# Scores times tokens times value weights in place of values of all tokens, in a diffusion layer on 8 cores

## The chip, the cores and the metric

The kernel runs on all 8 cores of one Trainium2 chip. Each core computes 64 of the 512 latent tokens on its own: nothing is exchanged, so what all tokens need is computed on every core. The metric is the time of the slowest core in microseconds (us), median of several runs.

## The reference, cut to what matters

One layer: norm and modulation, one input projection into seven groups of 1024 columns, a gated MLP branch (A) and a bidirectional gated linear recurrence (B), an output projection, then a squared-ReLU MLP and a last norm. All is float32.

```python
h_lat = modulate(rms_norm(x, norm1_gain), sh1, sc1)      # 512 tokens x 2048
h_ctx = modulate(rms_norm(ctx, norm1_gain), csh1, csc1)  # 256 context tokens
lat = split(h_lat @ w_in)   # u, v, q, i, f_fwd, f_bwd, g: 1024 columns each
cx  = split(h_ctx @ w_in)
a_lat = gmlp_group(u, v, w_s, b_s, v_gain)
# per head of B, in each direction, over context and then latent tokens:
f = lb + (1 - lb) * sigmoid(z);  k = 1 - f;  b = cumsum(log f)
out_t = sum over s <= t of (sum_k q_tk k_sk exp(b_tk - b_sk)) * v_s   # v = group i
y = rms_norm(out_fwd + out_bwd, o_gain) * silu(g)
x = x + g1 * (concat(a_lat, y) @ w_out)
x = x + g2 * (square(relu(h2 @ w_ff1)) @ w_ff2)
return rms_norm(x, final_gain)
```

Heads 0 to 3 of B scan the latent tokens in raster order, heads 4 to 7 column by column of the 8 x 64 grid. The six modulation vectors come from silu(c) @ w_ada; the first two are needed before anything else, the other four only in the output part.

## The kernel before

**Units.** Weights come in units of 512 KB (128 partitions x 1024 float32), numbered in the order in which TensorE uses them. SyncE's queue issues all loads, in one order written out by hand; each load waits for its slot. Up to the output projection the units go through a ring of 5 slots (`RAW1`), so unit u waits for `unit_used` of u-5. From unit `U_OUT` on, a second ring of 37 slots (`RAW2`) lies over memory of the first part: 5 slots over the ada ring, free once all 128 ada sums are done, and the others free as the last gate units are used.

**First stage.** 64 tiles of the first third of w_ada (ada1) pass through 8 slots; TensorE multiplies them with silu(c) (L1068) in four chunks. Each chunk gives the modulation of 4 k tiles (128 of 2048 rows) of tokens, which VectorE and ScalarE scale and split into fp32r parts `h_hi` and `h_lo` (L701, L706). TensorE then runs the value projection of all 768 tokens for heads 0 to 3 over these k tiles (`values`, L1093 to L1095): 18 matmuls of 512 columns per k tile (6 token blocks, three products of high and low parts), in six banks, accumulated over 16 k tiles.

**Second stage.** First the group v of branch A for 128 tokens (L1231), then `own` groups for the core's own 64 tokens: q, g, q, g, u, u (L1119), turned by `turn_own`. In between, head by head, the gates of all tokens, forward and backward, two units each (`gate_units`, L1262 to L1264). A unit with gate or value weights is split: ScalarE makes `hi` (L458), GpSimd makes `lo` (L428). Gates in banks are turned into decays by ScalarE (`gate`, L526, L530), VectorE makes keys and queries (`prep_raster`, `prep_column`), then the scores in seven levels (`meet`, `grow`, `scores`, `merge`: one level is VectorE, TensorE, VectorE), then `far_scores`. `outputs` multiplies scores with values, `turn_out` turns a head's result. The levels of a head lie between the gate matmuls of the next head, at places written in `STEP_AT`. The values of heads 4 to 7 (`U_I2`) come as one block after head 3 and share banks with the gates.

**Ada sums.** The other two thirds of w_ada come as 128 tiles (`in_w_adat`) through 3 slots; VectorE sums each with one instruction (L728). `ADA_PLAN` says after which of VectorE's steps a tile is summed and behind which unit SyncE queues its load (`ADA_BEHIND` = 2 units later).

**Third stage.** Output projection (32 units), residual, first MLP matrix (128 units), second (128 units), all for 64 tokens, one unit per four matmul records (L1119, `own_pair`); each bank of results is copied by ScalarE (L558) and turned by TensorE (`turn_group`, L1306).

## Time and profile before

| what | value |
|---|---|
| median of 3 runs | 1153.35 us (1150.75 to 1155.44) |
| profiled execution, its time | 1146.75 us |
| its span (slowest core, 7) | 1144.6 us |
| spans of the 8 cores | 1123.4 to 1144.6 us |
| busy, share of the span | PE 83%, DVE 40%, ACT 17%, POOL 14% |
| moved by the core's DMA | 321.67 MB, mean 281 GB/s |

PE is TensorE's matmuls, PEld its weight loads, DVE VectorE, ACT ScalarE, POOL GpSimd, SPq SyncE's queue. A float32 matmul is recorded as two records; an fp32r matmul is one. The time of an execution lies about 2 us over the span.

### The profile page before, as it was taken

To read this page: it belongs to the slowest core of one execution; us is meant where nothing else is said; L and a number is where in the kernel's file an instruction comes from. 1 tells how busy PE (TensorE), PEld (TensorE's weight loads), DVE (VectorE), ACT (ScalarE), POOL (GpSimd) and SP (SyncE) were. 2 spreads that over 40 slices of the span, in tenths; PEclk is the share of its full clock that TensorE was granted. 3 is DMA by queue.
4 is the path that set the end of the run, shared out by engine and by line. 5 is a ranking of instruction groups with operands and counts; after the bars stand their busy time and mean duration, and the time that the engine had idled before them with its cause. 6 is when DMAs were issued, how large, how long until landed. Compare 5 with 4: busy or idle time off the path is not lost.

```text
span 1144.6 us, 11567 instructions; the slowest of 8 cores (1123.4 to 1144.6 us)
## 1 busy us (share of the span) xinstructions
PE 952.1 (83%) x4448; PEld 538.6 (47%) x4448; DVE 457.6 (40%) x1136; ACT 199.2 (17%) x311; POOL 157.3 (14%) x100
## 2 busy tenths in 40 slices
PE   0678889989898999979989899989987776777775
PEld 0135446356576677767768678553322121112121
DVE  4443333233848686746797963730000000000001
ACT  5122222021322233112113221210110000000000
POOL 0013222022122233302313210000000000000000
PEclk9989999999898989989989999999999999999999
DMA  9999977997667763888948489999999999999996
GB/s 281 291 273 281 291 222 228 321 297 267 226 239 248 262 225 130 286 264 259 316 160 270 136 269 316 324 331 342 326 331 340 324 339 334 327 337 333 328 342 228
DMA packets 97286, 321.67 MB, mean 281 GB/s; under 512 B 11728, under 2 KB 11856, under 8 KB 96464
## 3 DMA queue, kind: packets, MB, share of 16 engines
q1 hardware_dynamic: 97232, 320.94, 85.1%
q8 instruction: 35, 0.57, 0.2%
q14 instruction: 19, 0.16, 0.0%
HBM read 320.38 MB, written 0.52 MB: 280 GB/s over the span
## 4 chain that ended last, share of the span: by engine, by line
DMA 46%; PE 32%; DVE 12%; SPq 4%; issue 4%; ACT 1%; POOL 0%; DVEq 0%
DMA raw<-in_w_stream 21%; DMA ada_w<-in_w_adat 11%; PE bank L1119 10%; DMA ada_w<-in_w_ada 7%; DMA raw_work<-in_w_stream 5%; DVE ada_w L728 4%; SPq L389 3%; PE bank L1262 3%; PE bank L1263 3%; PE bank L1264 3%; PE bank L1231 2%; DMA raw<-in_w_gates 2%; PE bank L1093 2%; PE bank L1094 2%; PE bank L1095 2%
## 5 line engine op out<-in xcount | busy, mean ns | idle before, releaser
L428 POOL TENSOR_TENSOR lo<-raw,hi 128x512 fp32r<-128x512 f32 x96 | 157.1, 1658 | 531.6 <-ACT hi L458 531.4
L728 DVE SCALAR_TENSOR_TENSOR ada_w<-ada_w,c_row 128x1024 f32<-128x1024 f32 x128 | 174.3, 1371 | 129.6 <-DMA ada_w<-in_w_adat 128.7
L1262 PE MATMUL bank<-h_hi,hi 128*128 128x512 f32 x448 | 169.4, 378 | 8.2 <-POOL lo L428 7.9
L1263 PE MATMUL bank<-h_lo,hi 128*128 128x512 f32 x448 | 160.1, 357 | 0.0
L1119 PE MATMUL bank<-raw,hid 128*64 128x512 f32 x452 | 121.7, 624 | 46.2 <-DMA raw<-in_w_stream 46.0
L1264 PE MATMUL bank<-h_hi,lo 128*128 128x512 f32 x448 | 159.6, 356 | 0.0
L1119 PE MATMUL bank<-raw,xs 128*64 128x512 f32 x432 | 106.6, 617 | 17.4 <-DMA raw<-in_w_stream 14.4
L1262 PEld LDWEIGHTS bank<-h_hi,hi 128*128 128x128 f32 x448 | 88.3, 197 | 47.9 <-POOL lo L428 19.8
L458 ACT ACTIVATE hi<-raw 128x1024 fp32r<-128x1024 f32 x48 | 50.7, 1056 | 298.3 <-DMA raw<-in_w_gates 185.3
L1068 PE MATMUL bank<-ada_w,cs_wide 128*32 128x512 f32 x256 | 53.7, 654 | 53.8 <-DMA ada_w<-in_w_ada 53.8
L1263 PEld LDWEIGHTS bank<-h_lo,hi 128*128 128x128 f32 x448 | 88.7, 198 | 11.1
L1264 PEld LDWEIGHTS bank<-h_hi,lo 128*128 128x128 f32 x448 | 88.2, 197 | 12.1
L1119 PEld LDWEIGHTS bank<-raw,hid 128*64 128x64 f32 x452 | 23.3, 136 | 139.7 <-DMA raw<-in_w_stream 137.2
L1093 PE MATMUL bank<-hi,h_hi 128*128 128x512 f32 x192 | 80.3, 418 | 2.9 <-DVE h_lo L706 2.5
L1006 DVE SCALAR_TENSOR_TENSOR x<-bank,mod,x 128x64 f32<-128x64 f32 x16 | 3.4, 277 | 191.4 <-PE bank L1306 191.4
L1094 PE MATMUL bank<-lo,h_hi 128*128 128x512 f32 x192 | 76.8, 400 | 0.0
L1095 PE MATMUL bank<-hi,h_lo 128*128 128x512 f32 x192 | 76.6, 399 | 0.0
L1016 DVE TENSOR_TENSOR hid<-squares 128x256 f32<-128x256 f32 x16 | 6.8, 426 | 161.8 <-ACT squares L565 161.8
L1119 PEld LDWEIGHTS bank<-raw,xs 128*64 128x64 f32 x432 | 27.3, 139 | 84.9 <-DMA raw<-in_w_stream 48.6
L558 ACT ACTIVATE turn_in<-bank 128x512 f32<-128x512 f32 x24 | 14.3, 597 | 259.8 <-PE bank L1119 259.8
L1119 PE MATMUL bank<-raw,chunk 128*64 128x512 f32 x192 | 50.2, 615 | 4.6 <-DMA raw<-in_w_stream 3.6
L1068 PEld LDWEIGHTS bank<-ada_w,cs_wide 128*32 128x32 f32 x256 | 8.8, 112 | 89.7 <-DMA ada_w<-in_w_ada 47.7
(179 smaller groups left out, 941.1 us busy)
## 6 DMA issues: line engine op xcount, KB each, us to landing
raw<-in_w_stream SPq DMA_DIRECT2D x328, 512.0 KB, 18.4
ada_w<-in_w_adat SPq DMA_DIRECT2D x128, 512.0 KB, 5.8
ada_w<-in_w_ada SPq DMA_DIRECT2D x64, 512.0 KB, 11.2
raw_work<-in_w_stream SPq DMA_DIRECT2D x40, 512.0 KB, 18.9
raw<-in_w_gates SPq DMA_DIRECT2D x32, 512.0 KB, 6.8
x_all<-in_xt SPq DMA_DIRECT2D x4, 1536.0 KB, 17.2
chunk<-in_chunk_t SPq DMA_DIRECT2D x1, 1024.0 KB, 25.4
c_row<-in_c_row SPq DMA_DIRECT2D x1, 1024.0 KB, 6.9
```

The source lines that it names most:

```text
L389: sp.dma_start(ada1_w[:, n % ADA1_SLOTS, :, 0:width], src).then_inc(ada1_landed[n % ADA1_SLOTS], 16)
L428: pool.tensor_tensor(lo_of(u)[:, half], raw_of(u)[:, half], hi_of(u)[:, half].bitcast(F32), ALU.subtract).then_inc(lo_done, 1)
L458: act.activation(hi_of(u), raw_of(u), ACT.Copy).then_inc(hi_done, 1)
L728: dve.scalar_tensor_tensor(w, w, 1.0, c_row[:, half], ALU.mult, ALU.mult, accum_out=sums[:, n:n + 1]).then_inc(ada_summed, 1)
L1068: mm = pe.matmul(bank[6][32 * a:32 * a + 32, 0:CHUNKS[j] * P], cs_wide[:, k], ada1_w[:, n % ADA1_SLOTS, g, 0:CHUNKS[j] * P], start=(k < 2) ...
L1093: pe.matmul(bank[b][:], xh, wh, start=(kt == 0), stop=False)
L1094: pe.matmul(bank[b][:], xh, wl, start=False, stop=False)
L1095: mm = pe.matmul(bank[b][:], xl, wh, start=False, stop=(kt == KT - 1))
L1119: mm = pe.matmul(dst[half * OWN:(half + 1) * OWN, :], src[:, 2 * i + half, 0:OWN], raw_of(u)[:, half * HALF:(half + 1) * HALF], start=firs ...
L1262: pe.matmul(dst, wh, h_hi[:, kt, t], start=(kt == 0), stop=False)
L1263: pe.matmul(dst, wh, h_lo[:, kt, t], start=False, stop=False)
L1264: mm = pe.matmul(dst, wl, h_hi[:, kt, t], start=False, stop=(kt == KT - 1))
```

## The change

- No values of all tokens. Scores of a head stay in s_hi and s_lo (fp32r parts, `keep_scores`, `keep_rest`). After all heads a values stage of 16 units (`U_VALUES`, the group i) begins: `turn_tokens` transposes a k tile of h_hi and h_lo (12 transposes of 128x128), `keep_turned` copies it back; `mix_tokens` multiplies the turned tokens with the scores of four heads (18 matmuls of 256 columns); `take_values` multiplies the result with the value weights (4 fp32 matmuls of 64 columns). This runs over 16 k tiles for heads 0 to 3 and again for 4 to 7.
- The gates of heads 0 and 1 take the place of the values in the first stage (`pair_tile`).
- v of branch A becomes two own groups, between q and q; scores of the own row are added to the far scores through SEL_T. Norm and gate of the head outputs are done for four heads at once.
- ada1 tiles are laid out so that a tile is contiguous: one row of 4 KB per partition instead of two of 2 KB.
- The second ring has 42 slots: 3 free after the last split unit, 2 (keys) after the last far scores, 5 after all ada sums, 24 over the tokens (6 after each 4 k tiles of the second pass), 3 over s_lo, 5 over the first ring.
- `ADA_PLAN`: 96 tiles with the heads, 32 in the values stage.

Units before: values (8), v (16), q (8), heads 0 to 3 (40), values (8), heads 4 to 7 (32). After: pairs (8), q (8), heads 2 and 3 (28), heads 4 to 7 (44), own units left over (8), values (16). Both add up to 112. VectorE's and SyncE's orders are in the diff, cut:

```diff
+RAW1, HI1 = 5, 3
+ADA_BEHIND = 2
+OWN_GROUPS = [("q", 0), ("v", 0), ("v", 1), ("q", 1), ("g", 0), ("g", 1), ("u", 0), ("u", 1)]
+def stream_order():
+    own = [("own", n, i) for n in range(len(OWN_GROUPS)) for i in range(8)]
+    order = [("pair", i) for i in range(8)] + own[:8]
+    own = own[8:]
+    for h in range(2, HEADS):
+        count, places = (14, (2, 5, 9, 12)) if h < RASTER_HEADS else (11, (1, 4, 7, 9))
...
+STEP_AT[0] = [(_f[0], 1), (_f[0], 3), (_f[0], 5), (_f[0], 7), (_f[1], 1), (_f[1], 3), (_f[1], 5), (_f[1], 7)]
+STEP_AT[1] = [(_b[0], 5), (_b[0], 7), (_b[1], 1), (_b[1], 3), (_b[1], 5), (_b[1], 7), (gate_at(3, 0, 0), 0), (gate_at(3, 0, 0), 2)]
+for _h in range(2, HEADS - 1):
+    _b = [gate_at(_h + 1, 1, 0), gate_at(_h + 1, 1, 1)]
+    STEP_AT[_h] = [(_b[0], 1), (_b[0], 3), (_b[0], 5), (_b[0], 7), (_b[1], 1), (_b[1], 3), (_b[1], 5)]
...
+STEP_AT[7] = [(U_VALUES + _kt // 2, _kt % 2) for _kt in (4, 5, 6, 7, 8, 9, 10, 12)]
...
+    _before, _prep, _level, _end = {
+        0: (0, 0, (0, 0, 0, 0, 0, 0, 0), 2), 1: (0, 2, (1, 1, 1, 1, 1, 1, 1), 1),
+        2: (4, 2, (1, 1, 1, 1, 1, 2, 2), 1), 3: (4, 2, (1, 1, 1, 1, 1, 2, 2), 1),
+        7: (2, 1, (1, 1, 1, 1, 1, 1, 1), 0)}.get(_h, (4, 1, (1, 1, 1, 1, 1, 1, 2), 1))
     ADA_PLAN.append((("before", _h), _before, _at[0][0] - 4))
...
+for _i in range(8):
+    ADA_PLAN.append((("values", _i), 4, max(U_VALUES + _i, STEP_AT[7][S_FAR][0])))
...
+        PAIR_BANKS = ((B_F, B_B, B_CB), (B_CF, B_OUT, B_SCORE))
...
+            def wait_slot(what):
+                if what[0] == "hi":
+                    sp.wait_ge(unit_used, LAST_SPLIT + 1)
+                elif what[0] == "keys":
+                    sp.wait_ge(far_done, HEADS)
+                elif what[0] == "ada":
+                    sp.wait_ge(ada_summed, 2 * ADA_COLUMNS)
+                elif what[0] == "h":
+                    sp.wait_ge(mixed_tokens, KT + 4 * what[1] + 4)
...
-                src = w_ada[k * P:(k + 1) * P, 0:2 * D].rearrange("p (s c) -> p s c", s=2)[:, :, c:c + width]
+                sp.dma_start(ada1_w[:, n % ADA1_SLOTS], w_ada1[n].rearrange("p (s c) -> p s c", s=2)).then_inc(ada1_landed[n % ADA1_SLOTS], 16)
...
+            for u in range(8, U_VALUES + 8):
                 load_unit(u)
+                if u == 8 + 4:
+                    sp.wait_ge(ada1_cols, len(CHUNKS))
+                    sp.dma_start(c_row[:].rearrange("p a b -> p (a b)"), c_row_in.partition_broadcast(P)).then_inc(c_row_landed, 16)
...
+                if u == U_VALUES - 1:
+                    for ahead in range(U_OUT, U_OUT + HI1):
+                        load_unit(ahead)
+                ada_after(u)
+            for u in range(U_VALUES + 8, U_VALUES + 8 + ADA_BEHIND):
+                ada_after(u)
+            ahead = U_OUT + HI1
+            for u in range(U_VALUES + 8, U_OUT):
+                load_unit(u)
+                if u == U_VALUES + 9:
+                    for _ in range(7):
+                        load_unit(ahead)
+                        ahead += 1
+                elif u % 2 == 1 and u > U_VALUES + 9:
+                    for _ in range(6):
...
+            keep_turned(0)
+            for kt in range(KT):
+                if kt + 1 < KT:
+                    keep_turned(kt + 1)
+                keep_mixed(kt)
+                if kt == 13:
+                    keep_scores(HEADS - 1)
...
+            keep_rest(HEADS - 1)
+            for i in range(8):
+                ada(("values", i))
+            for g in range(2):
+                heads_gated(g)
+                heads_scaled(g)
...
+            def pair_tile(u, kt, heads):
+                for h in heads:
+                    fwd, bwd, bwd_ctx = PAIR_BANKS[h]
+                    for d, parts in ((0, [(fwd[:], slice(0, CTX + NEAR_ROWS * GRID_W))]), (1, [(bwd[:], slice(CTX, TOK)), (bwd_ctx[:, 0:CTX], slice(0, CTX))])):
...
+                if i == 0 and h == 0:
                     pe.wait_ge(own_out, 1)
+                    pe.wait_ge(gate_ready, 4)
...
+            def turn_tokens(kt):
+                    pe.wait_ge(turns_kept, kt)
+                for part in range(2):
+                    for b in range(6):
+                        mm = pe.transpose(dst, hl[:, part, kt, b * P:(b + 1) * P].bitcast(F32), IDENT)
...
+            def mix_tokens(g, kt):
+                for b in range(6):
+                    hh, hlow = (hl[:, part, kt, b * P:(b + 1) * P] for part in range(2))
+                    pe.matmul(dst, hh, s_hi[:, g, b], start=(b == 0), stop=False)
+                    pe.matmul(dst, hh, s_lo[:, g, b], start=False, stop=False)
+                    mm = pe.matmul(dst, hlow, s_hi[:, g, b], start=False, stop=(b == 5))
...
+            def take_values(g, kt):
+                n, u = KT * g + kt, U_VALUES + 8 * g + kt // 2
+                wait_unit(u)
+                pe.wait_ge(mixed_kept, n + 1)
+                for c in range(4):
+                    mm = pe.matmul(O_BANKS[g][:, c * OWN:(c + 1) * OWN], w, p_sb[:, n % 2, c * OWN:(c + 1) * OWN], start=(kt == 0 and c == 0), stop=(kt == KT - 1), skip_group_check=True)
...
+            for kt in range(KT):
+                if kt + 1 < KT:
+                    turn_tokens(kt + 1)
+                at(U_VALUES + kt // 2, kt % 2)
+                mix_tokens(0, kt)
+                if kt:
+                    take_values(0, kt - 1)
+            for kt in range(KT):
+                mix_tokens(1, kt)
+                if kt == 0:
+                    take_values(0, KT - 1)
+                else:
+                    take_values(1, kt - 1)
```

## Rows read from the trace of the kernel before

**Rows 1.** The page's header, and GB/s in 40 slices of the span.
```profile
span 1144.6 us, 11567 instructions; the slowest of 8 cores (1123.4 to 1144.6 us)
...
GB/s 281 291 273 281 291 222 228 321 297 267 226 239 248 262 225 130 286 264 259 316 160 270 136 269 316 324 331 342 326 331 340 324 339 334 327 337 333 328 342 228
```

**Rows 2.** Stretches: busy us and count by engine, clock, DMA share, GB/s.
```profile
5.00:60.00 55.00, 19.77 (x64) 3.08 (x64) 24.81 (x22) 18.49 (x22) 0.00 (x0) 0.97 0.98 298
...
237.00:440.00 203.00, 184.92 (x896) 137.34 (x897) 132.33 (x350) 53.10 (x73) 52.94 (x37) 0.92 0.71 246
...
514.00:715.00 201.00, 187.38 (x1066) 152.20 (x1066) 148.11 (x366) 44.51 (x66) 45.63 (x30) 0.97 0.74 246
...
800.00:1100.00 300.00, 230.70 (x977) 63.88 (x973) 9.81 (x29) 16.17 (x33) 0.00 (x0) 0.99 1.00 333
```

**Rows 3.** Waits of SyncE's queue: us in total, times, longest.
```profile
SPq L393 <- DVE ada_w L728: 269.9, 85, 18.9
```

**Rows 4.** TensorE in order of time: start, us, instruction (start to start is the pace).
```profile
561.77 0.39 PE L1264 MATMUL bank<-h_hi,lo 128*128 128x512 f32 x1
...
562.00 0.28 PE L1262 MATMUL bank<-h_hi,hi 128*128 128x256 f32 x1
...
562.11 0.28 PE L1263 MATMUL bank<-h_lo,hi 128*128 128x256 f32 x1
...
434.57 1.52 PE L1184 MATMUL bank<-v,far_sb 128*64 128x128 f32 x12
...
761.95 3.79 PE L1306 MATMUL bank<-const,turn_in 128*128 128x64 f32 x32
```

**Rows 5.** First and last ada1 tile: TensorE at the first, the chain at the last.
```profile
32.67 3.14 PE L1068 MATMUL bank<-ada_w,cs_wide 128*32 128x512 f32 x8 [32.67 <-DMA ada_w<-in_w_ada]
...
148.53 12.67 DMA ada_w<-in_w_ada
```

**Rows 6.** VectorE's prep of a raster head and the next one's; ScalarE's gates.
```profile
343.81 0.42 DVE L776 TENSOR_TENSOR keys<-gates,const 128x256 f32<-128x256 f32 x1
...
352.16 0.23 DVE L800 TENSOR_TENSOR k_meet<-kq 128x64 f32<-128x64 f32 x1
...
354.34 1.28 ACT L526 ACT_TABLE_LOAD   x1
...
356.26 0.81 ACT L530 ACTIVATE gates<-gates,lb,oml 128x512 f32<-128x512 f32 x1
...
394.44 0.42 DVE L776 TENSOR_TENSOR keys<-gates,const 128x256 f32<-128x256 f32 x1
```

**Rows 7.** TensorE behind an idle time: the pace of 512 columns.
```profile
301.01 0.48 PE L1152 MATMUL bank<-q_t,k_meet 128*64 128x64 f32 x2 [3.15 <-DVE k_meet L800]
...
302.01 0.63 PE L1263 MATMUL bank<-h_lo,hi 128*128 128x512 f32 x1
302.44 0.63 PE L1264 MATMUL bank<-h_hi,lo 128*128 128x512 f32 x1
...
300.00:310.00 10.00, 8.99 (x37) 7.33 (x38) 9.65 (x45) 2.69 (x3) 0.00 (x0) 0.68 0.41 137
```

**Rows 8.** VectorE in column heads: prep, its end, two levels, the next prep.
```profile
567.37 0.69 DVE L763 TENSOR_TENSOR gates<-gates,const 128x512 f32<-128x512 f32 x1
...
579.40 0.68 DVE L839 TENSOR_TENSOR keys<-keys 128x512 f32<-128x512 f32 x1
...
596.18 1.22 DVE L728 SCALAR_TENSOR_TENSOR ada_w<-ada_w,c_row 128x1024 f32<-128x1024 f32 x1
...
599.38 1.21 DVE L728 SCALAR_TENSOR_TENSOR ada_w<-ada_w,c_row 128x1024 f32<-128x1024 f32 x1
...
620.86 0.69 DVE L763 TENSOR_TENSOR gates<-gates,const 128x512 f32<-128x512 f32 x1
```

**Rows 9.** SyncE's queue: a run of ada tiles with nothing between.
```profile
477.98 22.85 SPq L393 DMA_DIRECT2D ada_w<-in_w_adat  x11
```

**Rows 10.** TensorE's last unit; the span ends at 1144.6.
```profile
1134.23 1.08 PE L1119 MATMUL bank<-raw,hid 128*64 128x512 f32 x4 [0.19 <-DMA raw<-in_w_stream]
```

## Prediction: what the change does to the time

> **What bounds the kernel now.** I read four views, in this order. The page's header and slices come first [rows 1]: a span of 1144.6 us, TensorE busy in 83% of it, and a last third in which the DMA line stands at 324 to 342 GB/s with every queue full. The table by stretches [rows 2] turns that into stages. Up to 160 us the transfers run at 273 to 298 GB/s while TensorE waits for ada tiles [rows 1, 2]. In the head stages, 237 to 440 and 514 to 715 us, TensorE is busy over 90%, but the transfers run at only 246 GB/s. From about 715 us on they run at 333 GB/s without a pause, and TensorE only follows. So the end is set by bytes: one unit of 512 KB costs 0.524 MB / 333 GB/s = 1.575 us, and each microsecond in which SyncE's queue is blocked before about 700 us comes back at the end. The page has 321.67 MB; at 333 GB/s that is 966 us, so 178 us of transfer time are lost, most of them while SyncE waits: 269.9 us for a slot of ada_w that VectorE must free [rows 3]. This is the view to keep in mind: the change cuts TensorE work, and TensorE is not what the last 430 us wait for.
>
> **TensorE work, part by part.** A 512-column fp32r matmul is issued every 0.229 us, a 256-column one every 0.115 us [rows 4]. The values of all tokens were 576 matmuls of 512 columns, half in the first stage and half after head 3: 66 us each. Removed behind the first stage: these 66 us, the `outputs` and `turn_out` of eight heads (12 records in 1.52 us in a raster head [rows 4]; with the rest about 2 us a head, 16 us), and the gates of heads 0 and 1, which move forward: per raster head 96 matmuls of 512 columns and 48 more of 512 plus 48 of 256 give 27.5 us, two heads 55 us (by k tile 12 x 0.229 + 6 x 0.115 = 3.44 us where the values took 18 x 0.229 = 4.12 us). Added: 576 matmuls of 256 columns in `mix_tokens`, 66 us; 128 fp32 matmuls with 64 columns in `take_values`, same shape as turn_group, 32 records in 3.79 us [rows 4], so 16 matmuls in 3.8 us and 4 in about 1.0 us, 32 times, 32 us; and 192 transposes. The trace has no transpose of 128x128. From below, one record of 128 moving columns costs 0.12 us (L1184, 12 in 1.52); from above, two records, 0.24 us. The single record of the old turn_out speaks for one, and I take 0.13 us, 1.56 us for 12, 25 us in all (range 23 to 46). Behind the first stage TensorE so loses 66 + 16 + 55 = 137 us and gains 66 + 32 + 25 = 123 us: **net 14 us**, against the 132 us of the values alone.
>
> **First stage.** The ada1 tiles are laid out so that a partition reads one row of 4 KB where it read two of 2 KB. Stretches of 2 KB rows show 273 to 298 GB/s, those of 4 KB rows 333 [rows 1, 2]. Tiles landed from 32.7 to 161.2 us [rows 5]; taking 298 as what 2 KB rows give at full share, 128 us x (1 - 298/333) = 13 us are gained (range 0 to 20, the latter from 285 as the rate before). The last four k tiles cost 4 x 3.44 instead of 4 x 4.12, 3 us. So the stage ends at 188 - 13 - 3 = 172 us. In sentences of its own: the Trainium skill, DMA: Bandwidth & Descriptors, Specifications, puts line rate at transfers of 512 B or more, by which both layouts would be equal; the sum would then be 13 us longer. The stretches disagree with it, though what else ran in them differs too.
>
> **From there to the first score, 37 us.** SyncE's queue holds units 8 to 11 by then; 12, c_row, ws and bs (1.5 MB together, they wait for ada1_cols), and 13 to 18 follow at 1.6 us each, so unit 18 lands 18 us after the stage's end. Then ScalarE's hi (1.06), keep_own (0.6), the turn (1.0), own_result (0.4): q is there at 21. Prep of a raster head takes 343.81 to 352.39, 8.6 us, and 1.5 more to prep_done [rows 6]. Scores of head 0 now also wait for gate_ready 4, since head 1's gates lie in the score bank, and gates of head 1 wait for prep_done of head 0: 2.7 us with a table load, 2.6 without [rows 6]. 21 + 10.1 + 5.3 = 37 us. TensorE stands idle for 17 of them with the ring full behind it, so SyncE is blocked too. After an idle of 3.15 us before L1152 the issue step is 0.43 us, where it was 0.23 [rows 4, 7], and the stretch's granted clock is 0.68: the lower level, 1.2 GHz. I charge 3.4 us to each such stall.
>
> **Heads.** Before, raster heads followed each other every 51 us (prep at 343.8 and 394.4 [rows 6]) and column heads every 53.5 us (567.4 and 620.9 [rows 8]); with 40 and 46.6 us of TensorE work, the rest is stalls and clock. In the column case VectorE is the chain: prep 12.7 us to the first score, levels of 3.2 us with one ada sum each [rows 8], then a burst of ada sums, each behind its transfer (11 issues in 22.85 us, 2.1 us each [rows 9]). After: heads 0 and 1 run their levels beside head 2's gates and 14 value units of 1.77 us; summed by instruction this takes 85 us to head 2's first score, at 122 us. Then head 3 at 173 (a raster head with 16 ada tiles, two units' wait), head 4 at 222, 5 at 273.5, 6 at 327: 51, 49, 51.5 and 53.5 us apart, much as before. The "before" ada tiles of a head are queued two units ahead of its scores, now behind both last gate units of the head before, so the chain 10.7 us (four sums) + 12.7 us (prep) starts about 29 us after the previous first score; it and the 47.5 us of TensorE work meet. Head 6's levels take 26 us, nine own units at the transfers' pace 12.5 us: the values stage begins **365.5 us** after the first stage, at 537 us. Bounds: 339 us with TensorE never waiting, 385 with 302 us of work behind the first score times 1.15, the excess of column heads (53.5 / 46.6).
>
> **Values stage, where I expect the time to go.** A k tile of the first pass costs 1.56 + 2.07 + 1.0 + 0.15 = 4.8 us; ScalarE's four copies (0.6 us each for 512 columns, as the pass between table load and L530 [rows 6]) fit beside. Head 7's scores sit at k tiles 4 to 10, its far scores at 12; with 8.3 us for them far_done comes at 4 + 12 x 4.8 + 8.3 = 70 us and, since keep_scores stands behind keep_mixed(13) on ScalarE, keep_rest is done at 80 us. Only now does VectorE start its last 32 ada sums. SyncE's queue is in order, and it has all 32 of these transfers **in front of** unit U_VALUES+8, with three slots for them. Tile 99 goes at 82 us, tile 127 follows 28 x 2.1 = 59 us later: SyncE is free at **141 us**. TensorE, done with the first pass at about 93 us, waits some 50 us for unit U_VALUES+8. Until 141 us only 7 units and some 42 ada tiles move, 77 us of transfers in 141. The 42 slots don't help here: three can be filled early, all others stand behind the ada tiles in the queue.
>
> **The end.** At 141 us there are 8 value units, 285 of the 288 later units and x_own to load: 294 x 1.575 = 463 us, with nothing in the way, as the second pass frees 6 slots per 12 us of work. Behind the last unit comes the same tail, 1134.2 to 1144.6, 10.4 us [rows 1, 10]. Span: 172 + 365.5 + 141 + 463 + 10.4 = 1152 us. The profiled execution had 1144.6 of span and 1146.75 of time, the median is 1153.35: (1152 + 2.2) x 1153.35 / 1146.75 = **1161 us**.
>
> **Rivals.** *The TensorE saving gets through* (faster): the head stages run at their TensorE work (339 instead of 365.5) and the first stage gains 20 us instead of 13. The busy shares over 0.9 speak for it; the periods of 51 and 53.5 us against 40 and 46.6 of work speak against. 1152 - 26.5 - 7 = 1118.5 of span, 1127 us. *The transposes are dear*: two records each, 1.3 us more per k tile up to tile 13, 18 us, so 1179 us, chance 0.09. Its stronger form is a low clock: with the clock at 1.2 GHz for the first pass its 13 tiles ahead of the far scores take twice 4.6 us, 60 us more, 1221 us, chance 0.04. In the trace the level fell only after idle time. In a sentence of its own: the Trainium skill, TensorE: Matmul & The Clock Gate, Part 4, says that transpose mode does not count as busy for the clock in the same way and measures some 275 ns for one in a kernel; no transpose in a row stands in this trace. *The heads stretch* as the raster ones did (15% over work, 385): 1181 us. *Not what it says*: that no values of all tokens saves TensorE work hardly holds by the sum above (14 us); this is part of my forecast, not a case beside it. *The 4 KB rows bring nothing*: 13 us later, 1174 us.
>
> **How the numbers follow.** Forecast (SyncE's queue behind 32 ada tiles eats the saving): 0.45, spread some 12 us to either side. Saving gets through, wholly or half: 0.27. Dear transposes or a low clock: 0.13. Stretched heads: 0.10. Rows of 4 KB without effect: 0.05. A measurement here tells 0.5% from no change, so faster means under 1147.6 and slower over 1159.1. Faster: 0.23 of the second case and 0.04 of the first, 0.27. Same: 0.17 of the first and 0.04 of the second, 0.21. Slower: the rest, 0.52. The range takes in most of the faster case and the 18 to 20 us of the dear ones: 1130 to 1192 us.
>
> **What the profile after would show.** Right: a first stage that ends near 172 us with over 310 GB/s; one TensorE gap of about 17 us before the first score of head 0; periods of about 50 us between heads; in the values stage a run of some 28 issues of ada tiles 2.1 us apart, a TensorE gap of about 50 us with `DMA raw` or its wait as releaser, and 230 to 260 GB/s in it; then 333 GB/s to the end. Wrong: the values stage starting before 515 us, ada sums done before far_done of head 7, k tiles of over 6 us (transposes), or a final stretch in which TensorE, not DMA, comes last.

## The result, and the profile after

| | kernel before | kernel after |
|---|---|---|
| median of the runs, us | 1152.05 (1149.26 to 1155.44) | 1189.86 (1187.30 to 1191.43) |
| profiled execution, its span on the slowest core, us | 1144.6 | 1189.7 |
| granted clock, mean by core | 0.954 to 0.969 | 0.918 to 0.939 |

The ratio is 1.034, with a 95% interval of 1.0311 to 1.037: the change makes the kernel 38 us slower. The forecast was 1161 us, 0.7% over the 1153.35 us that it started from. The sign was right and the size was not: 1190 us lies at the upper end of the range of 1130 to 1192, but the loss is five times the one that was forecast.

The page's header, its GB/s in 40 slices and the engines' shares of the chain that ended last (core 0):

```profile
span 1189.7 us, 12308 instructions; the slowest of 8 cores (1167.7 to 1189.7 us)
...
PE 940.2 (79%) x4800; PEld 554.3 (47%) x4800; DVE 440.7 (37%) x1132; ACT 204.3 (17%) x340; POOL 100.2 (8%) x68
...
GB/s 290 337 329 328 294 121 158 177 271 235 266 235 264 215 229 213 199 240 209 290 143 61 276 242 336 314 330 333 330 326 339 334 324 335 340 325 336 339 323 231
...
DMA 47%; PE 39%; DVE 10%; issue 1%; SPq 1%; ACT 1%; POOL 0%; DVEq 0%; ACTq 0%
```

The first five slices are faster than those in [rows 1] and the last third is as fast. What the kernel after loses, it loses between slice 6 and slice 24. The byte total is the same (321.80 MB, 966 us at 333 GB/s), so the lost transfer time has gone from 178 us to 224.

The table of stretches: length, busy us and count of PE, PEld, DVE, ACT, POOL, then clock, DMA share and GB/s. The rows answer to [rows 2].

```profile
5.00:60.00 55.00, 21.10 (x79) 4.28 (x80) 28.19 (x29) 20.83 (x25) 3.11 (x3) 1.00 1.00 327
60.00:160.00 100.00, 92.90 (x472) 53.94 (x469) 45.48 (x88) 29.84 (x55) 32.32 (x14) 0.95 0.87 285
160.00:200.00 40.00, 24.41 (x85) 11.92 (x83) 7.78 (x18) 8.59 (x11) 2.49 (x2) 0.83 0.65 197
...
600.00:650.00 50.00, 50.00 (x444) 50.00 (x443) 19.13 (x66) 20.09 (x42) 0.00 (x0) 1.00 0.32 103
650.00:700.00 50.00, 11.72 (x101) 11.52 (x98) 30.40 (x50) 3.50 (x8) 0.00 (x0) 0.64 0.73 241
...
800.00:1100.00 300.00, 234.36 (x990) 69.11 (x989) 12.96 (x36) 18.04 (x37) 0.00 (x0) 0.97 1.00 332
```

Two rows carry the story of the values stage. From 600 to 650 us TensorE is full, at full clock, and the transfers stand at 103 GB/s. From 650 to 700 us TensorE is nearly idle while VectorE sums the last tiles, 30 us of work in 50.

TensorE's longest waits, then SyncE's (us in total, times, longest), and SyncE's queue at the end of the values stage (start, us, what, count). The second fence answers to [rows 3], the third to [rows 9].

```profile
PE bank L1182 <- DMA ring<-in_w_stream: 76.3, 150, 3.1
PE bank L1346 <- DMA raw<-in_w_stream: 54.1, 1, 54.1
PE bank L1127 <- DMA ada_w<-in_w_ada: 41.1, 20, 31.0
```

```profile
SPq L416 <- DVE ada_w L786: 277.7, 84, 16.8
...
SPq L407 <- PE bank L1334: 28.8, 4, 8.6
```

```profile
618.26 90.80 SPq L416 DMA_DIRECT2D ada_w<-in_w_adat  x33
709.10 0.91 SPq L407 DMA_DIRECT2D raw<-in_w_stream  x2
```

The picture that was predicted is there: 33 tiles in one run of SyncE's queue, unit U_VALUES+8 behind them at 709.1, and one TensorE wait of 54.1 us (about 50 predicted). What was missed lies ahead of it. The times of core 0, each stage counted from the end of the one ahead; a head is dated by its first score:

| step | predicted us | measured us | difference |
|---|---|---|---|
| first stage ends | 172 | 166.2 | -5.8 |
| to head 0's first score | 37 | 37.6 | +0.6 |
| to head 2's | 85 | 88.0 | +3.0 |
| head 2 to 3 | 51 | 64.9 | +13.9 |
| head 3 to 4 | 49 | 51.8 | +2.8 |
| head 4 to 5 | 51.5 | 60.9 | +9.3 |
| head 5 to 6 | 53.5 | 60.2 | +6.7 |
| head 6 to the values stage | 38.5 | 44.8 | +6.3 |
| to SyncE free of tiles | 141 | 134.7 | -6.3 |
| to the end of the span | 473.4 | 480.6 | +7.2 |

The differences add to 37.7 us, the whole distance between the predicted span of 1152 and 1189.7. The rows from head 0's first score to the values stage are 42.6 us of it. Core 0 is the slowest core; over all eight the periods from head 2 to head 6 are 64.9, 53.6, 59.2 and 59.3 us in the mean, and head 7's first score comes at 579 to 600 us (600 on core 0), so the picture is the same and its size some us smaller.

The stretches of three of these periods, in the columns of before (heads 2 to 3, 4 to 5, 5 to 6):

```profile
291.80:356.70 64.90, 56.99 (x287) 43.73 (x287) 47.37 (x127) 16.57 (x22) 12.46 (x10) 0.89 0.71 237
408.50:469.35 60.85, 52.63 (x293) 42.02 (x293) 44.09 (x119) 12.40 (x18) 10.31 (x8) 0.91 0.69 237
469.35:529.57 60.22, 56.24 (x292) 45.10 (x292) 44.67 (x120) 12.51 (x18) 10.36 (x8) 0.86 0.63 213
```

Each has 4 to 8 us of idle TensorE and a clock of 0.86 to 0.91. The one with the lowest clock has the least idle time in it, but starts right behind a wait of 5.68 us. The idle time has names. TensorE in order of time (start, us, instruction, and in brackets the idle time before it and its releaser); the first two are gate units, the third is head 5's first score:

```profile
307.66 0.50 PE L1284 MATMUL bank<-hl,hi 128*128 128x512 f32 x1 [1.81 <-POOL lo L467]
325.38 0.50 PE L1284 MATMUL bank<-hl,hi 128*128 128x512 f32 x1 [4.32 <-POOL lo L467]
...
469.35 0.91 PE L1206 MATMUL bank<-q_t,keys 128*128 128x64 f32 x3 [5.68 <-DVE keys L890]
```

Why head 5's keys came late stands in SyncE's queue, and then in the chain of waits (start, us, what; pieces under 0.1 us are left out at each "..."):

```profile
437.60 0.43 SPq L416 DMA_DIRECT2D ada_w<-in_w_adat  x1
438.38 0.33 SPq L407 DMA_DIRECT2D raw<-in_w_gates  x1
439.11 0.52 SPq L407 DMA_DIRECT2D raw<-in_w_stream  x1
439.67 12.47 SPq L416 DMA_DIRECT2D ada_w<-in_w_adat  x4
452.19 0.44 SPq L407 DMA_DIRECT2D raw<-in_w_stream  x1
```

```profile
439.11 0.52 SPq L407
...
439.67 9.92 DMA ada_w<-in_w_adat
...
449.61 2.18 DVE ada_w L786 x2
451.81 3.63 DMA ada_w<-in_w_adat
...
455.60 1.02 issue
...
456.70 0.60 DVE gates L814
```

The tiles that stand ahead of head 5's preparation are queued behind a gate unit and a stream unit. VectorE, with nothing else to do, waits for them and starts the preparation at 456.7, 17.6 us after the stream unit went. My term for this was 10.7 us, four sums with their transfers always ahead. The whole period adds up from this chain: 30.6 us from head 4's first score to that unit, 17.6 us, and 12.7 us of preparation give 60.9, where the prediction has 29, 10.7 and 12.7 us, 52.4.

### The profile page after: what moved, and what is told of

Read it like the earlier page. It is cut to its first block, busy times and chain, and to the rows that moved or that the text cites. A ratio compares the mean times of both kernels' runs of the same rounds, so it can differ in the third digit from the quotient of the medians.

```text
span 1189.7 us, 12308 instructions; the slowest of 8 cores (1167.7 to 1189.7 us)
## 1 busy us (share of the span) xinstructions
PE 940.2 (79%) x4800; PEld 554.3 (47%) x4800; DVE 440.7 (37%) x1132; ACT 204.3 (17%) x340; POOL 100.2 (8%) x68
## 2 busy tenths in 40 slices
DMA packets 89098, 321.80 MB, mean 270 GB/s; under 512 B 11728, under 2 KB 11856, under 8 KB 88272
## 4 chain that ended last, share of the span: by engine, by line
DMA 47%; PE 39%; DVE 10%; issue 1%; SPq 1%; ACT 1%; POOL 0%; DVEq 0%; ACTq 0%
DMA ring<-in_w_stream 27%; DMA ada_w<-in_w_adat 9%; PE bank L1182 8%; DMA ada_w<-in_w_ada 8%; PE bank L1284 4%; PE bank L1285 3%; PE bank L1286 3%; DVE ada_w L786 3%; DMA raw<-in_w_stream 2%; PE bank L1346 2%; PE bank L1127 2%; PE bank L1206 2%; PE bank L1332 2%; PE bank L1316 2%; PE bank L1333 2%; PE bank L1334 2%
## 5 line engine op out<-in xcount | busy, mean ns | idle before, releaser
L786 DVE SCALAR_TENSOR_TENSOR ada_w<-ada_w,c_row 128x1024 f32<-128x1024 f32 x128 | 159.1, 1253 | 117.1 <-DMA ada_w<-in_w_adat 116.4
L1182 PE MATMUL bank<-ring,hid 128*64 128x512 f32 x512 | 138.0, 629 | 51.6 <-DMA ring<-in_w_stream 51.6
L1182 PE MATMUL bank<-ring,xs 128*64 128x512 f32 x512 | 130.0, 627 | 28.0 <-DMA ring<-in_w_stream 24.7
L1284 PE MATMUL bank<-hl,hi 128*128 128x512 f32 x352 | 139.2, 395 | 12.4 <-POOL lo L467 12.4
L467 POOL TENSOR_TENSOR lo<-raw,hi 128x512 fp32r<-128x512 f32 x64 | 100.0, 1582 | 435.6 <-ACT hi L497 435.6
L1285 PE MATMUL bank<-hl,hi 128*128 128x512 f32 x352 | 129.4, 368 | 0.0
L1286 PE MATMUL bank<-hl,lo 128*128 128x512 f32 x352 | 128.8, 366 | 0.0
L1284 PEld LDWEIGHTS bank<-hl,hi 128*128 128x128 f32 x352 | 72.8, 207 | 39.8 <-POOL lo L467 17.9
L1285 PEld LDWEIGHTS bank<-hl,hi 128*128 128x128 f32 x352 | 73.1, 208 | 10.1 <-issue 1.5
L1286 PEld LDWEIGHTS bank<-hl,lo 128*128 128x128 f32 x352 | 73.1, 208 | 9.6
L1346 PE MATMUL bank<-p_sb,raw 128*128 128x64 f32 x256 | 33.1, 274 | 54.1 <-DMA raw<-in_w_stream 54.1
L1182 PE MATMUL bank<-raw,chunk 128*64 128x512 f32 x192 | 51.3, 649 | 13.6 <-DMA raw<-in_w_stream 13.6
L1332 PE MATMUL bank<-s_hi,hl 128*128 128x256 f32 x192 | 58.6, 305 | 0.0
L1346 PEld LDWEIGHTS bank<-p_sb,raw 128*128 128x128 f32 x256 | 32.4, 198 | 54.3 <-DMA raw<-in_w_stream 54.3
L1334 PE MATMUL bank<-s_hi,hl 128*128 128x256 f32 x192 | 55.7, 290 | 0.0
```

What stands on the lines that cost most here:

```text
L467: pool.tensor_tensor(lo_of(u)[:, half], raw_of(u)[:, half], hi_of(u)[:, half].bitcast(F32), ALU.subtract).then_inc(lo_done, 1)
L786: dve.scalar_tensor_tensor(w, w, 1.0, c_row[:, half], ALU.mult, ALU.mult, accum_out=sums[:, n:n + 1]).then_inc(ada_summed, 1)
L1182: mm = pe.matmul(dst[half * OWN:(half + 1) * OWN, :], src[:, 2 * i + half, 0:OWN], raw_of(u)[:, half * HALF:(half + 1) * HALF], start=firs ...
L1284: pe.matmul(dst, wh, h_hi[:, kt, t], start=(kt == 0), stop=False)
L1285: pe.matmul(dst, wh, h_lo[:, kt, t], start=False, stop=False)
L1286: mm = pe.matmul(dst, wl, h_hi[:, kt, t], start=False, stop=(kt == KT - 1))
```

## Experiments

Ratios are to the kernel before, measured beside each run on the same chip. The kernel after has 1.034, so 0.01 is about 11.5 us. The median of the kernel before was 1148.8 us on the chip of e1 to e4, 1163.9 on that of e5 to e8, 1151.1 on that of e9 to e12 and 1161.7 on that of e13 and e14. "Sooner" and "later" are therefore worked out from the ratios, times 1152 us; times in us, and the expectations in us, don't compare across chips as they stand. Head periods are read from core 0 unless told. Lines of code that are left out are marked "...".

### The 4 KB rows alone, and undone (e1, e2)

```diff
-                c, width = CHUNK_AT[j] * P, CHUNKS[j] * P
-                src = w_ada[k * P:(k + 1) * P, 0:2 * D].rearrange("p (s c) -> p s c", s=2)[:, :, c:c + width]
-                sp.dma_start(ada1_w[:, n % ADA1_SLOTS, :, 0:width], src).then_inc(ada1_landed[n % ADA1_SLOTS], 16)
+                sp.dma_start(ada1_w[:, n % ADA1_SLOTS], w_ada[n].rearrange("p (s c) -> p s c", s=2)).then_inc(ada1_landed[n % ADA1_SLOTS], 16)
...
+def ada1_tiles(w):
...
+    return w.reshape(KT, P, 2, n, D // n).transpose(3, 0, 1, 2, 4).reshape(n * KT, P, 2 * D // n)
```

> The kernel before with one part of the change alone: the 32 tiles of the first conditioning stage lie contiguous in memory, so a partition's row of a tile is 4 KB and not 2 KB. Theory (the first stage is bound by transfers, and the longer rows are what made it shorter): the stretch from 5 to 60 us goes from 298 GB/s to about 327, as it did in the kernel after, the first stage ends 13 to 20 us sooner, and nothing behind it waits for anything else, so the end comes as much sooner: 1132 to 1139 us beside 1152. Rival (the shorter first stage of the kernel after comes from the gates that moved and from what is queued, the rows do nothing): 1150 to 1154 us.

> The kernel after with this one part undone: the 32 tiles of the first stage are read in 2 KB rows again. Theory: the first stage ends 13 to 20 us later and the whole is shifted by that, 1203 to 1210 us beside 1190. Rival (the stages behind the first have slack that takes the delay up, or rows don't matter): 1188 to 1194 us.

Both change all 64 tiles of ada1 (the expectations say 32). The kernel before with 4 KB rows: 1139.92 us, ratio 0.990 (0.9864 to 0.9935), 11.6 us faster. The kernel after without them: 1209.29 us, ratio 1.051 (1.046 to 1.0561), some 19 us slower than the kernel after. The first 60 us of each on its slowest core, first e1, then e2:

```profile
5.00:60.00 55.00, 21.56 (x80) 4.33 (x80) 28.97 (x27) 21.15 (x25) 3.91 (x3) 0.98 0.99 329
```

```profile
5.00:60.00 55.00, 17.64 (x58) 3.27 (x60) 25.13 (x26) 18.81 (x23) 0.00 (x0) 1.00 0.94 284
```

The rate follows the layout in both kernels: 329 and 327 GB/s with 4 KB rows, 298 and 284 with 2 KB. The edit changes two things at once, the length of a row and where the rows lie: in the new layout a tile is one block of memory, in the old one its rows stand apart in w_ada. No run separates them, so what is shown is the worth of the layout, 12 to 19 us. It is the part of the change that pays. The rest of it, without them, costs 59 us.

### Value units ahead of the last tiles (e3)

```diff
-            for u in range(U_VALUES + 8, U_VALUES + 8 + ADA_BEHIND):
-                ada_after(u)
+            for u in range(U_VALUES + 8, U_VALUES + 11):
+                load_unit(u)
+            amid = {97 + 3: U_VALUES + 11, 97 + 5: U_VALUES + 12, 97 + 9: U_VALUES + 13, 97 + 12: U_VALUES + 14, 97 + 16: U_VALUES + 15}
+            for m, at in enumerate(ADA_UNIT):
+                if at + ADA_BEHIND >= U_VALUES + 8:
+                    load_ada(m)
+                    if m in amid:
+                        load_unit(amid[m])
             ahead = U_OUT + HI1
...
+            for _ in range(7 + 6 + 6 + 6):
+                load_unit(ahead)
+                ahead += 1
```

> The kernel after with another order of transfers between the last head and the values stage: the weight units of the values stage are queued ahead of, and among, the last 32 conditioning tiles instead of behind them; all the transfers are still made, each as often. Theory (the stretch is bound by VectorE's conditioning sums and by the transfers they hold back, so TensorE's gap of 54 us is cover and not loss): the gap goes, the last pass of the values stage comes some 50 us sooner, but the end moves only by what the bytes that now fill the held stretch are worth, 13 to 16 us: 1174 to 1177 us. Rival (TensorE's gap is itself the loss): the end moves by the gap, to 1136 to 1145 us.

1187.09 us, ratio 1.032 (1.0269 to 1.0372): 2 us from the kernel after, within both intervals. TensorE's waits on the slowest core:

```profile
PE bank L1181 <- DMA ring<-in_w_stream: 113.2, 201, 13.5
...
PE bank L1181 <- DMA raw<-in_w_stream: 13.5, 6, 6.4
```

The wait of 54.1 us is gone, and the waits for ring units have grown from 76.3 to 113.2 us. TensorE runs through its second pass sooner and then waits for the output stage's weights. So TensorE's largest single gap was cover. Not even my 13 to 16 us came: on core 0 SyncE was done with the tiles 74 us after head 7's far scores (628.5 to 702.6) where it took 68.3 us before (640.8 to 709.1), as the units now share the stretch with the tiles and each tile waits longer.

### Tiles ahead of the preparation queued sooner (e4)

```diff
-    ADA_PLAN.append((("before", _h), _before, _at[0][0] - 4))
+    ADA_PLAN.append((("before", _h), _before, _at[0][0] - 7))
...
-    ADA_PLAN.append((("end", _h), _end, _at[S_FAR][0]))
+    ADA_PLAN.append((("end", _h), _end, _at[S_FAR][0] - 1))
```

> The kernel after with the conditioning tiles of each head's first summing block queued three units sooner, and the tile of its last block one unit sooner; same bytes, same sums. Theory (each head's preparation waits for tiles that are queued behind unit transfers, 19 us from the last gate unit to the preparation where 10.7 was counted): the periods of heads 3 to 6 go from about 60 us to about 54, VectorE's idle rows on conditioning tiles shrink to under 2 us, and the end comes 25 to 30 us sooner: 1160 to 1165 us. Rival (TensorE's added work or its lower clock sets the heads' pace): the periods stay within 1 us and the end at 1187 to 1192 us.

1196.24 us, ratio 1.040 (1.0351 to 1.0453): no gain. VectorE's wait for tiles did fall, from 116.4 to 80.0 us on the slowest cores, but the periods from head 4 to 6 went only from 60.9 and 60.2 to 57.9 and 56.4, by some 1.6 us each in the mean of the eight cores, and the one from head 6 to head 7 grew from 65.6 to 70.0 in that mean. SyncE's queue and the chain of waits of core 0 show what is late now:

```profile
431.86 9.40 SPq L416 DMA_DIRECT2D ada_w<-in_w_adat  x5
441.30 0.43 SPq L407 DMA_DIRECT2D raw<-in_w_stream  x1
441.77 0.43 SPq L407 DMA_DIRECT2D raw<-in_w_gates  x1
```

```profile
434.86 4.79 DMA ada_w<-in_w_adat
...
439.67 1.24 DVE ada_w L786 x2
440.93 0.33 SPq L416
...
441.30 0.43 SPq L407
...
441.77 7.47 DMA raw<-in_w_gates
```

The fifth tile has no slot until a sum ends at 440.9, and the gate unit stands behind it. The queue is served in order, so whichever of tile and unit is put first, the other is late. My theory that an earlier place repairs it fell here. What stayed was the theory that VectorE's sums, three slots and one queue make one chain.

### Sixteen tiles left out in the heads (e5)

```diff
-        2: (4, 2, (1, 1, 1, 1, 1, 2, 2), 1), 3: (4, 2, (1, 1, 1, 1, 1, 2, 2), 1),
-        7: (2, 1, (1, 1, 1, 1, 1, 1, 1), 0)}.get(_h, (4, 1, (1, 1, 1, 1, 1, 1, 2), 1))
+        2: (4, 2, (1, 1, 1, 1, 1, 2, 2), 1), 3: (0, 2, (1, 1, 1, 1, 1, 2, 2), 1),
+        7: (2, 1, (1, 1, 1, 1, 1, 1, 1), 0)}.get(_h, (0, 1, (1, 1, 1, 1, 1, 1, 2), 1))
...
+TILES = len(ADA_UNIT)
```

> The kernel after without the four conditioning tiles that stand ahead of the preparation of each of heads 3 to 6: 16 of the 128 tiles are neither loaded nor summed, and their sums are taken as zero (this part of the computation is left out). The run before it left open what holds the head periods at 57 to 60 us against the 51.5 and 53.5 that I had counted; with these tiles only queued sooner, TensorE's three waits of 2.1 to 2.6 us remained, and a gate unit came late in their place. Theory A (one chain through VectorE: a slot of ada_w comes free only by a sum, SyncE waits for it, and the next gate unit or tile stands behind it in the queue): without the tiles the periods of heads 3 to 6 go to 52 to 54 us, and the end comes 24 to 32 us sooner, 1158 to 1166 us. Theory B (TensorE's work and its clock hold the periods, the tiles only fill waits): periods go down by 1 us or less, and the end moves by what 16 tiles of transfer are worth later, 0 to 8 us: 1182 to 1190 us.

1180.01 us, ratio 1.0143 (1.0103 to 1.0182): 23 us sooner. Heads 4 to 5 and 5 to 6 on core 0:

```profile
411.67:462.47 50.80, 49.43 (x295) 39.40 (x293) 36.70 (x101) 11.45 (x17) 12.46 (x8) 1.00 0.61 215
462.47:513.84 51.37, 49.65 (x294) 39.47 (x293) 37.75 (x111) 11.90 (x17) 11.20 (x8) 1.00 0.62 217
```

The same 293 or so matmuls as in the kernel after, 49.5 us of them, in 50.8 and 51.4 us instead of 60.9 and 60.2, and at a clock of 1.00 instead of 0.91 and 0.86. On all eight cores these two periods are 50.8 to 55.0 us, 52 in the mean where they were 59.2 and 59.3. So four tiles ahead of a head's preparation cost it 7 us in the mean and 9 to 10 on core 0: they make TensorE wait, and behind the waits its clock is lower, which costs again. Without them TensorE is busy for all but 1.5 us of a period. Theory A holds in these two periods. Those from head 2 to 3 and from 3 to 4 hardly moved (60 to 68 and 53 to 57 us), and the end came 23 us sooner where 24 to 32 were expected. The run leaves out the tiles' sums on VectorE (4.9 us a head) along with their transfers, so it prices the tiles as they stand and doesn't tell a sum from a wait for its transfer.

### The tiles on another queue (e6)

```diff
-            def load_ada(m):
-                sp.wait_ge(*((ada_summed, m - ADA_SLOTS + 1) if m >= ADA_SLOTS else (ada1_cols, len(CHUNKS))))
-                sp.dma_start(ada_w[:, m % ADA_SLOTS], w_adat[m]).then_inc(ada_landed[m % ADA_SLOTS], 16)
...
+            def load_ada(m):
+                pool.wait_ge(*((ada_summed, m - ADA_SLOTS + 1) if m >= ADA_SLOTS else (ada1_cols, len(CHUNKS))))
+                pool.dma_start(ada_w[:, m % ADA_SLOTS], w_adat[m]).then_inc(ada_landed[m % ADA_SLOTS], 16)
+
+            queued = 0
             for u in SPLIT:
+                for m in range(queued, len(ADA_UNIT)):
+                    if ADA_UNIT[m] + ADA_BEHIND < u:
+                        load_ada(m)
+                        queued = m + 1
...
```

> The kernel after with all 128 conditioning tiles issued by GpSimd's queue instead of SyncE's; same tiles, same three slots, same sums in the same order; SyncE's queue holds only units, and the six units that go into the slots of the first token rows come ahead of the five that need the slots of ada_w. Theory A (the loss is SyncE's wait for ada_w, in which units stand behind a tile): SyncE never waits for VectorE any more in the heads, the periods of heads 3 to 6 go to about 54 us (-20 to -25 us in all), and in the values stage units move while VectorE sums (-13 to -20 us): 1145 to 1157 us. Rival (VectorE's own row of sums is the length of both stages, whatever stands in SyncE's queue): 1180 to 1190 us. Second rival: GpSimd computes the low parts of the gate units, and a tile that waits for a slot now holds these: periods over 62 us, above 1195 us.

1241.47 us, ratio 1.0655 (1.0615 to 1.0696). The second rival: head periods of 70.8 and 71.4 us. GpSimd's wait on core 0:

```profile
POOL ada_w L452 <- DVE ada_w L783: 288.0, 84, 21.3
```

SyncE's wait of 277.7 us has become GpSimd's of 288.0, and now the low parts of the gate units stand behind it. The wait isn't a property of SyncE but of three slots emptied by VectorE. Whether a queue that holds neither units nor an engine's own work would free them was not tried.

### Tiles moved into head 7, and all moves together (e7, e8)

```diff
-        7: (2, 1, (1, 1, 1, 1, 1, 1, 1), 0)}.get(_h, (4, 1, (1, 1, 1, 1, 1, 1, 2), 1))
+        7: (2, 1, (2, 2, 2, 2, 2, 2, 2), 8)}.get(_h, (4, 1, (1, 1, 1, 1, 1, 1, 2), 1))
...
-    ADA_PLAN.append((("values", _i), 4, max(U_VALUES + _i, STEP_AT[7][S_FAR][0])))
+    ADA_PLAN.append((("values", _i), 2 if _i else 3, max(U_VALUES + _i, STEP_AT[7][S_FAR][0])))
```

> The kernel after with 15 of the 32 conditioning tiles that are summed behind the last head moved into head 7: two sums in each of its levels instead of one, eight behind its far scores; 17 remain for the values stage. Theory (the values stage is as long as its row of sums behind keep_rest, 2.1 us for a tile, and VectorE has room in the levels of head 7, where TensorE needs 4.8 us for a k tile): SyncE's last wait for ada_w ends some 31 us sooner, and the end comes 25 to 31 us sooner, 1159 to 1165 us. Rival (a second sum makes each level longer by a transfer time, so that far scores come as much later as tiles were moved): 7 x 2.1 = 15 us given back, so 1174 us. Second rival (what is freed is lost since nothing behind it can start): 1187 to 1192 us.

1175.63 us, ratio 1.0087 (1.0056 to 1.0118): 29 us sooner, as expected, with the same bytes and the same sums. SyncE's queue on core 0:

```profile
615.92 56.73 SPq L416 DMA_DIRECT2D ada_w<-in_w_adat  x27
672.70 0.91 SPq L407 DMA_DIRECT2D raw<-in_w_stream  x2
```

SyncE is free at 672.7 instead of 709.1, and the span of this core ends at 1159.2 instead of 1189.7. Core 0 flatters the move: over the eight cores SyncE is free at 679 us in the mean instead of 699, and the spans are 15 us shorter, on a chip on which the kernel before takes 12 us longer. By the ratio, 15 tiles moved brought 1.9 us each. There was room for them: in the kernel after VectorE idles for 15.4 us between head 7's far scores and its first sum of the values stage, at 649.8 us, since it waits for ScalarE's copy of the scores.

> The kernel after with three changes of its transfer plan together: value units ahead of and among the last tiles (alone measured at 2 us), the tiles before each head queued sooner (alone measured at no gain), and 15 tiles moved into head 7. If the moved tiles bring 25 to 31 us and the first two keep their small effects: 1155 to 1165 us. If their effects add up only once the values stage no longer waits (a unit can then move in the time that is freed): 1130 to 1145 us, which would be faster than the kernel before. If the sums are given back in head 7: 1175 to 1185 us.

1175.47 us, ratio 1.0104 (1.0063 to 1.0145): nothing on top of e7, as in the first case. The orders of e3 and e4 bring nothing with these tiles moved either.

### Six slots for the last tiles, tiles spread, both (e9, e10, e14)

```diff
+ADA_SIX = min(m for m, at in enumerate(ADA_UNIT) if at + ADA_BEHIND >= U_VALUES)
+ADA_SLOT = [m % ADA_SLOTS if m < ADA_SIX else (m - ADA_SIX + 3) % 6 for m in range(2 * ADA_COLUMNS)]
...
+        ada_more = nc.alloc_sbuf_tensor_at("ada_more", [P, 3, UNIT], F32, offset=ring1_at + RAW1 * 4 * KB)
```

> The run with 15 tiles moved into head 7, and now six slots instead of three for the conditioning tiles that are queued once the last gate unit is split: the three extra ones lie where the high parts of the gate units lay, so the three units of the output stage that were loaded there early are loaded later. Theory (with three slots a tile goes each 2.1 us because a slot is held through its transfer and its sum, not because of VectorE at 1.25 us or the transfer rate at 1.6 us a tile): the row of 27 issues in 56.7 us shrinks to some 43 us, three units of 1.6 us are given back, and the end comes 5 to 10 us sooner than in the run with the 15 tiles alone: a ratio of 1.000 to 1.004 to the kernel before. Rival (VectorE's place in line and not the slots sets the pace): a ratio of 1.008 to 1.013.

The rest of the edit loads the three units of these `hi` slots behind the last sum. 1153.29 us, ratio 1.002 (0.9998 to 1.0041): 7 to 8 us sooner than e7. The first and the last of the 27 tiles on core 0, and the units behind them:

```profile
609.84 5.54 SPq L428 DMA_DIRECT2D ada_w<-in_w_adat  x3
...
648.31 2.62 SPq L428 DMA_DIRECT2D ada_more<-in_w_adat  x3
652.23 4.24 SPq L428 DMA_DIRECT2D ada_w<-in_w_adat  x3
656.51 0.99 SPq L415 DMA_DIRECT2D raw<-in_w_stream  x2
```

The 27 tiles take 46.6 us, 1.7 us each, where e7 took 56.7 us, 2.1 each. Within the row, groups of three go 3.4 to 3.9 us apart, 1.1 to 1.3 us a tile, which is VectorE's own time for a sum; but these are tiles that had landed while VectorE was held up by the heads' work and by ScalarE (4.9 us). At the end the transfers are the bound: from 645 to 656 us they run at 331 GB/s, and VectorE waits for tiles again, up to 1.4 us. So the 2.1 us a tile of [rows 9] were in part the three slots, one of which is held through its transfer and its sum. With six the row goes near the 1.6 us of a transfer.

```diff
-        0: (0, 0, (0, 0, 0, 0, 0, 0, 0), 2), 1: (0, 2, (1, 1, 1, 1, 1, 1, 1), 1),
+        0: (2, 0, (0, 0, 0, 0, 0, 0, 0), 4), 1: (0, 2, (1, 1, 1, 1, 1, 1, 1), 3),
...
+    ADA_PLAN.append((("values", _i), 1 if _i < 5 else 2, max(U_VALUES + _i, STEP_AT[7][S_FAR][0])))
```

> The run with 15 tiles moved into head 7, and 6 more of the 17 remaining ones summed in heads 0 and 1: two before the first scores, two more behind each of these heads. Theory (from 160 to 240 us the transfers ran at 148 to 197 GB/s and VectorE was under two thirds busy, so these tiles find free room, while each tile that leaves the values stage brings 2.1 us): 8 to 12 us sooner than the run with the 15 tiles alone, a ratio of 0.998 to 1.002. Rival (heads 0 and 1 are a chain through VectorE, so that the sums make each of them as much longer): a ratio of 1.007 to 1.012.

1157.42 us, ratio 1.0067 (1.004 to 1.0094): 2 us instead of 8 to 12, within the noise of both runs. The last run of tiles did shrink, from 27 issues in 56.7 us to 21 in 42.3 on core 0. The rival accounts for some of what was given back: from head 0's first score to head 2's core 0 took 89.7 us, and 89.5 in e7, but over the eight cores it is 91.7 and 89.0 in the mean. The rest of the 14 us stays open. The two traces can't settle it, since that of e10 is the shortest of its ten executions, that of e7 the longest of its five, and the chips differ.

> The kernel after with both repairs of the plan: 15 tiles in head 7, six slots for the last tiles, and 6 tiles more summed in heads 0 and 1. Alone the six slots gave a ratio of 1.002 to the kernel before, the 6 tiles a gain of 2 us. If the effects add: 0.998 to 1.002. If the last tiles now go at 1.6 us each, the 6 tiles bring less than their 2 us: 1.001 to 1.004. Neither theory makes it faster than the kernel before with 4 KB rows (0.990).

1163.35 us beside 1161.68 for the kernel before on this chip, ratio 0.9996 (0.9971 to 1.0021). With the plan of its tiles mended the kernel after is level with the kernel before. It isn't faster than the kernel before with the 4 KB rows alone (0.990), which is the best of all that ran.

### TensorE's work in the values stage (e11, e12)

```diff
-                for b in range(6):
+                blocks = 3 if g else 6
+                for b in range(blocks):
...
-                    mm = pe.matmul(dst, hlow, s_hi[:, g, b], start=False, stop=(b == 5))
+                    mm = pe.matmul(dst, hlow, s_hi[:, g, b], start=False, stop=(b == blocks - 1))
```

> The kernel after with only three of the six token blocks mixed in the second pass of the values stage (the part of the sum over the other blocks is left out): 144 of 288 matmuls of 256 columns less, 16.5 us of TensorE time at full clock, all of it behind the point at which SyncE's queue is free of conditioning tiles. Theory (behind that point the end is set by transfers): 0 to 5 us sooner, 1185 to 1190 us, a ratio of 1.029 to 1.034; the 5 us since a second pass that runs late holds some slots of the ring. Rival (TensorE's idle stretch made it the bound of what follows): 15 to 20 us sooner, a ratio of 1.017 to 1.021.

1192.25 us, ratio 1.0353 (1.0317 to 1.0389). Taking half of the second pass's mixing away changes nothing. Behind SyncE's free point TensorE's work isn't on the path.

```diff
+                        pe.transpose(dst, hl[:, part, kt, b * P:(b + 1) * P].bitcast(F32), IDENT)
                         mm = pe.transpose(dst, hl[:, part, kt, b * P:(b + 1) * P].bitcast(F32), IDENT)
```

> The kernel after with every transpose of the values stage made twice: 192 more of 128 columns, 12 in each k tile. The profile of the kernel after shows 12 of them in 1.35 to 1.5 us, and the 14 k tiles ahead of the last far scores stand on the path to VectorE's last sums. Theory: a k tile takes 6.3 to 6.6 us instead of 5.2, the last sums begin 16 to 20 us later, and the end comes 16 to 20 us later, a ratio of 1.048 to 1.052. Rival (ScalarE's copies or VectorE's levels and not TensorE pace the first pass): 0 to 5 us later, 1.034 to 1.038. Second rival (transposes let the clock fall): over 40 us later, above 1.069.

1207.67 us, ratio 1.0474 (1.0424 to 1.0525): 15 us later. From head 7's first score to its far scores, eight k tiles, core 0 took 51.3 us instead of 40.8, 1.3 us more a k tile. So ahead of the far scores the same engine's work counts: 15 of the 18 us that 1.3 us make over 14 k tiles. The transposes in the kernel after (in order of time), and the first 40 us of this stretch in e12:

```profile
609.11 1.48 PE L1316 MATMUL bank<-const,hl 128*128 128x128 f32 x12
```

```profile
600.00:640.00 40.00, 40.00 (x358) 40.00 (x358) 13.54 (x48) 12.15 (x25) 0.00 (x0) 1.00 0.31 93
```

Twelve in 1.48 us: each is one record, one goes every 0.12 us, and the granted clock stands at 1.00 with twice as many of them. The Trainium skill, TensorE: Matmul & The Clock Gate, Part 4, measured some 275 ns for one in a kernel with bf16 data, and says that they don't count as busy for the clock in the same way. The duration of one record of 4-byte data agrees (273 ns); as a price it doesn't, since the next one starts after 120 ns. No fall of the clock shows here, but matmuls stand between the transposes of each k tile, so these runs don't test a long row of transposes. By 275 ns each, twelve more would have cost 3.3 us a k tile; 1.3 were measured.

### Head 2's tiles left out (e13)

```diff
-        2: (4, 2, (1, 1, 1, 1, 1, 2, 2), 1), 3: (4, 2, (1, 1, 1, 1, 1, 2, 2), 1),
+        2: (2, 0, (0, 0, 0, 0, 0, 0, 0), 0), 3: (4, 2, (1, 1, 1, 1, 1, 2, 2), 1),
...
+TILES = len(ADA_UNIT)
```

> The kernel after without 14 of the 16 conditioning tiles of head 2's plan: two of the four ahead of its preparation, the two in it, the nine in its levels and the one behind it are neither loaded nor summed, and their sums are taken as zero (this part of the computation is left out); the four ahead of head 3 stay. Theory (from head 2's first score to head 3's, TensorE waited 6.1 us for low parts of gate units that stood in SyncE's queue behind tiles without a slot, and its clock fell to 0.89 in that stretch as it does behind idle time): the period goes from 65 us to 52 to 56 us, and the end comes 18 to 26 us sooner, a ratio of 1.011 to 1.018. Rival (the stretch holds the work of 14 units, which is as long whatever the tiles do): the period stays at 62 us or more, and the end moves by 0 to 10 us, a ratio of 1.025 to 1.034.

1188.21 us beside 1161.68, ratio 1.0213 (1.0175 to 1.0252): 15 us sooner, between the two cases. Head 2 to head 3 on core 0:

```profile
286.12:343.95 57.83, 54.85 (x286) 42.29 (x286) 34.56 (x105) 16.26 (x22) 14.42 (x10) 0.92 0.53 176
```

The period is 57.8 us instead of 64.9 (55.1 to 59.5 over the eight cores, 57.5 instead of 64.9 in the mean), the one before it 49.2 instead of 54.1, and the waits for low parts, 9.4 us from 205 to 360 us, are down to 0.2. About half of the 13.9 us that I missed here is the tiles. The other half is still there without them, at 54.9 us of busy TensorE and a clock of 0.92. The one wait left inside the period, 3.0 us at 337.6, stands ahead of branch A's mixing (`mix_values`), and one of 2.2 us right ahead of the period. Whether they or the work make the rest was not tried.

## Why the prediction was right in sign and wrong in size

- **The first stage** came out well: 166.2 for 172. The rate was right (327 GB/s for the 333 assumed), and e1 and e2 show 12 and 19 us for my 13. The Trainium skill, DMA: Bandwidth & Descriptors, Specifications, puts line rate at transfers of 512 B or more, by which both layouts would be equal. The runs don't bear that out: 284 to 298 GB/s with 2 KB rows that stand apart, 327 to 329 with 4 KB rows in one block. Which of the two differences counts is open.
- **The gap ahead of head 0** (37 for 37.6) and **the way to head 2** (85 for 88) held in length. The one TensorE gap of 17 us that was forecast in the first of them is two of 7.4 us and one of 2.3, for a unit's transfer, for ScalarE's gates and for its copy of q.
- **A slip in the work removed**: "96 matmuls of 512 columns and 48 more of 512 plus 48 of 256" counts 48 too many. 96 of 512 and 48 of 256 give the 27.5 us that the sum uses, so the sum stands. The upper end of 20 us for the rows is 18.5 by its own figures.
- **The step that failed is "Heads"**: 365.5 us from the first stage to the values stage, measured 408.2. Its term "the chain 10.7 us (four sums) + 12.7 us (prep)" was mis-sized: the 10.7 us measured 17.6. I had seen that the tiles ahead of a preparation now stand behind both last gate units, and then priced them as if their transfers were always ahead. VectorE waited for them instead, 17.6 us from the last unit ahead of them to head 5's preparation. And I let that chain and TensorE's 47.5 us "meet", as if the later of two took nothing from the other: in the trace TensorE waits for the keys, and its clock then is 0.86 to 0.91. I had priced such a stall at 3.4 us of clock, but took these periods over from the kernel before and added none; the same matmuls took 3.2 and 6.6 us longer than in e5. E5 shows both together: 9 to 10 us a period on core 0, 7 in the mean of the cores. For head 2 to 3 I took the 51 us of an average raster head; 57.8 are measured even without head 2's tiles, 64.9 with them. What makes the other half of that miss, and the 6.3 us from head 6 to the values stage, stays open.
- **What I counted as a rival** named the right stage, with too low a chance: *the heads stretch*, 1181 us, 0.10. Its bound of 385 us was still 23 short, because it scaled the stalls of the kernel before and not the one that the new order makes.
- **The values stage** was right: 134.7 us for 141, SyncE's run of tiles 2.1 us apart, the gap of 54 us for 50. The reason given, that SyncE's queue and not TensorE sets the end, is shown from both sides: e3 removes TensorE's gap and gains nothing clear of noise, e7 frees SyncE sooner (20 us in the mean of the cores, on a slower chip) and gains 29 us by the ratio. A k tile took 5.1 us for 4.8.
- **The transposes** were rightly taken at one record and 0.13 us each (0.12 measured), so the rival of dear transposes fell (e12), and in the trace that of a low clock (0.94 from the stage's start to head 7's far scores, 1.00 from 600 to 650 us).
- **The rate behind it** (294 units in 463 us) held within 7 us. 28.8 us of SyncE's waits are for the second pass of the mixing, which had run late; that e11 gains nothing says that they are not what counts.
- **That the saving gets through** (0.27) was wrong for the reason given in the first part: the net work removed was small by my own sum, and e11 shows that 16.5 us more removed behind the free point bring nothing.

## What to carry to other kernels

When the end is set by bytes, date the moment at which the loading queue is no longer held by a consumer, and price a change by how it moves that moment; TensorE's longest gap may be nothing but cover. If a change moves a group of small transfers to the end of the work, spread them into stages where their consumer has idle time, and count their slots: with three slots a tile took 2.1 us, with six 1.7, near the 1.6 us of its transfer. For a chain through an in-order queue, add up from the trace who stands ahead of whom; two chains that "meet" can cost more than the longer one, since here TensorE's clock was at 0.86 to 0.91 around its waits and at 1.00 without them. And take a change apart: here the new layout of ada1 gains 1.0% alone, and the rest of the change hid that.

## What the runs showed of the hardware

- Tiles with two rows of 2 KB for each partition, apart in memory, moved at 284 to 298 GB/s from 5 to 60 us; tiles in one block, one row of 4 KB for each partition, at 327 to 329, on eight cores at once.
- 128x128 transposes of 4-byte data go every 0.12 us, each shown as a record of 273 ns; 24 of them in each k tile, among its matmuls, left the granted clock at 1.00.
- Waits of TensorE of 2.5 to 5.7 us are dear through the clock: with 8 us of a 61 us period idle, spent waiting for keys and scores, the granted clock was 0.91, without the tiles 1.00, and some 293 matmuls took 52.6 and 49.4 us. The next period, with 4 us idle in it and 5.7 right ahead of it, was at 0.86 and took 56.2 us.
